# Pacing the last 14 weight loads of a hybrid decoder layer by their own landings

## The chip, the cores and the metric

The kernel runs on all 8 cores of one Trainium2 chip. Every core runs the same program on its own share of the work, and there is no exchange between the cores on the chip. The metric is the device time of the slowest core, in microseconds (us), the median of several executions. Before the change it is 445.58 us (three executions, 445.23 to 446.58).

## The reference, cut to what matters

One decoder layer over 256 tokens of width 2048, all in float32. It is a chain of large matrix products with attention between them:

```python
h = _rms(x, norm_g)
proj = h @ w_in                      # queries, keys, values, gates, indexer, merge gates
o_nsa = nsa_mixer(...) * silu(nz)    # compressed, selected and sliding-window attention
o_dsa = dsa_mixer(...) * silu(dz)    # indexer, top-k keys, attention
y = sigmoid(mg_nsa) * (o_nsa @ w_up_nsa) + sigmoid(mg_dsa) * (o_dsa @ w_up_dsa)
x = x + y @ w_out
x = x + (p @ w_ple_proj) * sigmoid(_rms(x, ple_norm_g) @ w_ple_gate)
```

The last two lines are the stage around the change. `w_ple_proj` is the embedding projection, and `w_ple_gate` is the gate.

## The kernel before, in words

Each core owns 64 tokens and one half of the output columns of most products. The tokens are few and the weights are many, so the kernel is a stream of weights: about 147 MB per core go through a ring of 14 slots in SBUF. A slot holds one chunk of 128 partitions x 2048 float32, which is 1 MB.

The loads stand in the list `LOADS`, in the order in which TensorE needs them (`BLOCKS`). Most loads carry two chunks, 2 MB, into two adjoining slots. The last ones are smaller. In order, they are:

- `out0`, `out1`: `w_out`, 8 chunks each. The last load of two chunks is called out15 here (chunks `out1` 5 and 6), and the last chunk of `out1`, 1 MB by itself, is called out17.
- `ple`: the embedding projection, one load of 1 MB.
- `ga`: the first 384 of every 512 columns of the gate, 8 loads of 0.75 MB, ga0 to ga7.
- `gb`: the other 128 columns, 5 loads of 0.5, 0.5, 0.5, 0.25 and 0.25 MB, gb0 to gb4.

SP issues all of them from one loop. Ahead of each load it waits until TensorE has used up what stood in the slot (`chunk_used`), and then it issues at once. Every slot has its own semaphore `landed[slot]`. A load spreads over the 16 DMA engines of the core, and each engine adds 1 to the semaphore when its part is in, so that a count of 16 more says that the last engine is done. `LANDING[c]` holds the slot and the count at which chunk c is there. TensorE waits for that count in `chunk(c)` before its matmuls on the chunk (the helper `own`, whose matmuls are line 888 of the profile). The issue of a load is line 299.

Behind the last load, SP issues three of the four stores of the result (line 304), each once VectorE has finished it (line 856). ACT issues the fourth (line 579). The end of the kernel is this: the last matmuls on gb, a tanh on ScalarE (line 576), two operations on VectorE (lines 853 and 856), and the stores.

Of the kernel before, what the change touches and what calls it, by code (L numbers as in the profile page):

```python
# [25 lines left out]
P = 128  # L26
# [34 lines left out]
CHUNK = 4 * N  # L61
# [5 lines left out]
START, END = {}, {}  # L67
# [5 lines left out]
RING = 14  # L73
PAIRED = range(2, N_COMMON + 16, 2)
LOADS = [(c, 2 if c in PAIRED else 1) for c in range(N_CHUNKS) if c - 1 not in PAIRED]


def _landings():

    count, of = [0] * RING, {}  # L80
    for first, n in LOADS:
        count[first % RING] += 1
        for c in range(first, first + n):
            of[c] = (first % RING, 16 * count[first % RING])
    return of


LANDING = _landings()

GATES = {"ga": (slice(0, 384), (2,) * 8), "gb": (slice(384, N), (4, 4, 4, 2, 2))}  # L90


KEY_BLOCKS = ("kc", "ks", "dk", "kw")
# [23 lines left out]
def build(nc, x_t, vec_d, p_t, w2_d, w_small, w_stream, w_gate, w_ple, out):  # L117
    ctx = ExitStack()

    def sb(name, shape, stack=None, dtype=F32):  # L120
        return (stack or ctx).enter_context(nc.sbuf_tensor(name, shape, dtype))

    def sem(name):
        return ctx.enter_context(nc.semaphore(name))

    with ctx:
# [70 lines left out]
        ple = sb("ple", [P, N])  # L197
# [49 lines left out]
        landed = [sem(f"landed{s}") for s in range(RING)]  # L247
# [23 lines left out]
        def bank_of(name, t=0):  # L271
            return (TURN[name] + t) % NACC
# [6 lines left out]
        at = 0  # L279
        for name, (cols, kts) in GATES.items():  # L280
            for i, n in enumerate(kts):
# [7 lines left out]
        @block.sync  # L289
        def _(sp):  # L290
            for c in range(2):
                sp.dma_start(hT[:, 8 * c:8 * c + 8, :], x_t[c].rearrange("p (k t) -> p k t", t=T)).then_inc(x_in[c], 16)
            for c, n in LOADS:
                if c + n > RING:

                    sp.wait_ge(chunk_used, c + n - RING)
                src, slot = sources[c], c % RING
                dst = ring[:, slot:slot + 2, :].rearrange("p c n -> p (c n)") if n == 2 else ring[:, slot, 0:src.shape[-1]]
                sp.dma_start(dst, src).then_inc(landed[slot], 16)

            for n, name, half in ((0, "ga", 0), (0, "ga", 1), (1, "gb", 0)):
                cols = GATES[name][0]
                sp.wait_ge(out_ready, n + 1)
                sp.dma_start(out[:, half * N + cols.start:half * N + cols.stop],
                             g_t[half * OWN:(half + 1) * OWN, cols]).then_inc(stored, 16)
            sp.wait_ge(stored, 64)
# [88 lines left out]
        def _(act):  # L395
# [177 lines left out]
            act.wait_ge(ss2_step, 4)  # L573
            for name, (cols, _) in GATES.items():
                act.wait_ge(chunk_used, END[name])
                s.activation(g_t[:, cols], acc[bank_of(name)][:, 0:cols.stop - cols.start], ACT.Tanh, scale=half_rstd[:, 0:1]).then_inc(g_tanh, 1)
            act.wait_ge(out_ready, 2)
            cols = GATES["gb"][0]
            act.dma_start(out[:, N + cols.start:N + cols.stop], g_t[OWN:P, cols]).then_inc(stored, 16)
# [3 lines left out]
        def _(dve):  # L583
# [266 lines left out]
            dve.wait_ge(acc_out[bank_of("ple")], TURN["ple"] // NACC + 1)  # L850
            for n, (cols, _) in enumerate(GATES.values()):
                dve.wait_ge(g_tanh, n + 1)
                v.scalar_tensor_tensor(out=g_t[:, cols], in0=g_t[:, cols], scalar=1.0, in1=ple[:, cols], op0=ALU.add,
                                       op1=ALU.mult).then_inc(g_step, 1)
                dve.wait_ge(g_step, n + 1)
                v.tensor_tensor(g_t[:, cols], g_t[:, cols], x2[:, 0, cols], ALU.add).then_inc(out_ready, 1)
# [3 lines left out]
        def _(pe):  # L860
# [20 lines left out]
            def own(name, src, kts, hook=None, per=None, width=N):  # L881

                o, kt = acc_free(name), 0
                for i, n in enumerate(per or (2,) * (kts // 2)):
                    w = chunk(START[name] + i)
                    for k in range(n):
                        for half in range(2):
                            e = mm.matmul(o[half * OWN:(half + 1) * OWN, 0:width], src[:, kt, :],  # L888
                                          w[:, (2 * k + half) * width:(2 * k + half + 1) * width], start=(kt == 0),
                                          stop=(kt == kts - 1))  # L890
                        kt += 1
                    e.then_inc(chunk_used, 1)
                    if hook:
                        hook(i)
# [264 lines left out]
            for name, hook in (("ga", during_gate), ("gb", None)):  # L1159
                cols, kts = GATES[name]  # L1160
                own(name, x2T, KD, hook, kts, cols.stop - cols.start)
# [95 lines left out]
```

## Time and profile before

| | us |
|---|---|
| median of 3 executions | 445.58 (445.23 to 446.58) |
| the profiled execution's own time | 445.37 |
| span of its slowest core, core 6 | 443.6 |
| spans of the eight cores | 440.8 to 443.6 |
| TensorE busy on core 6 | 386.9 (87%) |
| DMA from HBM on core 6 | 146.99 MB read |

The span is what the profile shows from a core's first instruction to its last. The profiled execution's own time is 1.8 us more than the span of its slowest core; that part lies outside the instructions. All times of rows are of core 6 and count from the start of its span. TensorE's 87% are no bound by themselves, since its time between matmuls depends on when weights land.

### The profile page before, as it was taken

The page shows a single profiled execution, that of the slowest core. Times are in us where ns is not written, and L with a number is a line of the kernel's source. Part 1 is how long each engine was busy: PE and PEld are TensorE (multiplying, and loading weights), DVE is VectorE, ACT ScalarE, POOL GpSimd, SP SyncE. Part 2 cuts the span into 40 slices and gives each one's busy share as a digit, 9 for nine tenths or more (in the row PEclk, how much of TensorE's full clock was granted, in tenths as well). Part 3 has the DMA queues.
Part 4 walks back from the last instruction along what each step waited for, and adds up shares of the span by engine and source line. Part 5 has one row for each costly group of instructions (what it writes and reads, how often), then busy time and mean ns, then how long its engine had stood idle before and what let it go on. Part 6 is the DMA issues. An engine that isn't in the chain of part 4 may idle for free.

```text
span 443.6 us, 4620 instructions; the slowest of 8 cores (440.8 to 443.6 us)
## 1 busy us (share of the span) xinstructions
PE 386.9 (87%) x1965; PEld 195.8 (44%) x1965; DVE 112.2 (25%) x231; ACT 87.3 (20%) x151; POOL 20.7 (5%) x49
## 2 busy tenths in 40 slices
PE   0699999969999999999999999999985758766966
PEld 0694332228843885238735854344421213222323
DVE  3915104724204221025214411331300101010101
ACT  3704011024123112123215213321200000000000
POOL 3001001000006001001010010000000000000010
PEclk9999888877888888888999999999999999899899
DMA  8999999999999999999999999999999999999993
GB/s 247 338 332 338 340 331 344 344 350 344 340 340 337 343 337 344 346 341 344 346 334 347 337 341 340 338 343 344 338 343 344 343 350 344 340 343 334 340 324 114
DMA packets 12581, 147.55 MB, mean 333 GB/s; under 512 B 1552, under 2 KB 1936, under 8 KB 3856
## 3 DMA queue, kind: packets, MB, share of 16 engines
q1 hardware_dynamic: 12048, 146.84, 97.2%
q10 hardware_dynamic: 512, 0.42, 0.3%
q8 instruction: 15, 0.25, 0.2%
q14 instruction: 6, 0.05, 0.0%
HBM read 146.99 MB, written 0.26 MB: 332 GB/s over the span
## 4 chain that ended last, share of the span: by engine, by line
PE 54%; DMA 32%; DVE 6%; issue 4%; ACT 3%; POOL 0%; DVEq 0%; ACTq 0%
DMA ring<-in_w_stream 25%; PE acc L888 22%; PE acc L907 8%; PE acc L909 7%; PE acc L908 7%; DMA ring<-in_w_gate 5%; PE acc L943 2%; PE acc L923 2%; PE aux_s L1060 2%; DMA vec<-in_vec 2%; ACT prob L543 1%; DVE x_own L604 1%; DVE w_lo L723 1%; ACT w_hi L426 1%; PE aux_t L958 1%
## 5 line engine op out<-in xcount | busy, mean ns | idle before, releaser
L888 PE MATMUL acc<-ring,h_own 128*64 128x512 f32 x576 | 146.1, 653 | 3.2 <-DMA ring<-in_w_stream 3.2
L888 PEld LDWEIGHTS acc<-ring,h_own 128*64 128x64 f32 x576 | 40.6, 146 | 85.7 <-issue 78.2
L907 PE MATMUL acc<-w_hi,hT_hi 128*128 128x512 f32 x128 | 54.3, 424 | 2.5 <-DVE w_lo L723 2.5
L723 DVE TENSOR_TENSOR w_lo<-ring,w_hi 128x2048 fp32r<-128x2048 f32 x16 | 37.6, 2348 | 74.6 <-ACT w_hi L426 74.6
L909 PE MATMUL acc<-w_lo,hT_hi 128*128 128x512 f32 x128 | 53.7, 420 | 0.0
L908 PE MATMUL acc<-w_hi,hT_lo 128*128 128x512 f32 x128 | 53.6, 418 | 0.0
L888 PE MATMUL acc<-ring,yT 128*64 128x512 f32 x128 | 32.8, 657 | 13.1 <-DMA ring<-in_w_stream 13.1
L888 PE MATMUL acc<-ring,oT 128*64 128x512 f32 x128 | 31.0, 626 | 13.4 <-DMA ring<-in_w_stream 13.4
L426 ACT ACTIVATE w_hi<-ring 128x2048 fp32r<-128x2048 f32 x16 | 30.6, 1912 | 52.9 <-PE acc L909 33.3
L907 PEld LDWEIGHTS acc<-w_hi,hT_hi 128*128 128x128 f32 x128 | 26.6, 208 | 11.8 <-issue 6.4
L908 PEld LDWEIGHTS acc<-w_hi,hT_lo 128*128 128x128 f32 x128 | 26.7, 209 | 5.4
L909 PEld LDWEIGHTS acc<-w_lo,hT_hi 128*128 128x128 f32 x128 | 26.5, 207 | 5.6
L943 PE MATMUL acc<-ring,hT 128*128 128x64 f32 x64 | 14.2, 423 | 15.1 <-DMA ring<-in_w_small 14.5
L888 PEld LDWEIGHTS acc<-ring,yT 128*64 128x64 f32 x128 | 9.3, 148 | 33.8 <-DMA ring<-in_w_stream 17.4
L888 PEld LDWEIGHTS acc<-ring,oT 128*64 128x64 f32 x128 | 8.8, 143 | 34.7 <-DMA ring<-in_w_stream 19.6
L943 PEld LDWEIGHTS acc<-ring,hT 128*128 128x128 f32 x64 | 13.8, 332 | 15.3 <-DMA ring<-in_w_small 14.5
L888 PE MATMUL acc<-ring,x2T 128*64 128x384 f32 (+1 forms) x128 | 16.2, 387 | 4.9 <-DMA ring<-in_w_gate 4.6
L819 DVE SCALAR_TENSOR_TENSOR mg_t<-mg_t,acc 128x512 f32<-128x512 f32 x4 | 2.8, 688 | 44.4 <-PE acc L888 44.4
L888 PEld LDWEIGHTS acc<-ring,x2T 128*64 128x64 f32 x128 | 7.5, 136 | 12.9 <-DMA ring<-in_w_gate 7.1
L404 ACT ACTIVATE yT<-aux_t 128x512 f32<-128x512 f32 x2 | 1.2, 597 | 50.0 <-PE aux_t L932 50.0
L830 DVE TENSOR_SCALAR x<-acc 128x512 f32<-128x512 f32 x2 | 1.4, 692 | 37.9 <-PE acc L888 37.9
L371 POOL TENSOR_TENSOR xf<-kvT,vec 128x240 f32<-128x240 f32 x8 | 7.5, 971 | 55.5 <-ACT kvT L404 55.5
(192 smaller groups left out, 245.9 us busy)
## 6 DMA issues: line engine op xcount, KB each, us to landing
ring<-in_w_stream SPq DMA_DIRECT2D x63, 2048.0 KB, 31.3
ring<-in_w_gate SPq DMA_DIRECT2D x8, 768.0 KB, 34.6
hT<-in_x_t SPq DMA_DIRECT2D x2, 1024.0 KB, 8.3
ring<-in_w_stream SPq DMA_DIRECT2D x2, 1024.0 KB, 26.9
ring<-in_w_gate SPq DMA_DIRECT2D x3, 512.0 KB, 24.6
ring<-in_w_ple SPq DMA_DIRECT2D x1, 1024.0 KB, 38.2
ring<-in_w_small SPq DMA_DIRECT2D x1, 832.0 KB, 12.8
ring<-in_w_gate SPq DMA_DIRECT2D x2, 256.0 KB, 22.9
```

The source lines that it names most:

```text
L371: g.tensor_tensor(xf[:, kv, l0:l0 + CSTR, grp * NC:(grp + 1) * NC], view[:, :, half:half + NC], vec[:, at:at + CSTR].unsqueeze(2).to_broad ...
L426: s.activation(w_hi[:, i % HI, :], ring[:, c % RING, :], ACT.Copy).then_inc(w_rounded, 1)
L543: s.activation(prob[:, br, :], prob[:, br, :], ACT.Exp, bias=neg_mx[:, br:br + 1], accum_out=rowsum[:, br + 1 if br < 2 else 3:br + 2 if b ...
L604: v.scalar_tensor_tensor(out=x_own[:, kts, :], in0=src, scalar=one, in1=x_own[:, kts, :], op0=ALU.mult, op1=ALU.add).then_inc(x_picked if ...
L723: v.tensor_tensor(w_lo[slot][:, :], ring[:, slot, :], w_hi[:, i % HI, :].bitcast(F32), ALU.subtract).then_inc(w_split, 1)
L888: e = mm.matmul(o[half * OWN:(half + 1) * OWN, 0:width], src[:, kt, :], w[:, (2 * k + half) * width:(2 * k + half + 1) * width], start=(kt ...
L907: mm.matmul(o[t][:, :], high, w_hi[:, i % HI, cols], start=(kt == 0), stop=False)
L908: mm.matmul(o[t][:, :], low, w_hi[:, i % HI, cols], start=False, stop=False)
L909: e = mm.matmul(o[t][:, :], high, w_lo[slot][:, cols], start=False, stop=(kt == KD - 1))
L923: e = mm.matmul(o[tile * NBP:(tile + 1) * NBP, 0:HID], xf[:, kv, pos, :], w[:, k * HID:(k + 1) * HID], start=(pos < 4), stop=(pos >= CLEN ...
L943: mm.matmul(o[:, t * ID:(t + 1) * ID], hT[:, kt, t * P:(t + 1) * P], w[:, kt * SMALL:kt * SMALL + ID], start=(kt == 0), stop=(kt == KD - 1))
L1060: e = mm.matmul(aux[b][half * OWN:(half + 1) * OWN, out_cols], stationary[:, half * OWN:(half + 1) * OWN], moving[half], start=starts[0], ...
```

## The change

Loads from `ple` on (14 of the 80) get a second wait ahead of their issue. `_paced()` goes back from each load over the loads before it and adds up their bytes. The first one that no longer fits into `AHEAD`, 1.5 MB, is the one whose landing on all 16 DMA engines SP now waits for. So when a load is issued, the last of the engines has at most 1.5 MB of loads (96 KB of its own) under way in front of it. Nothing else differs: the order of the loads, their sizes, their slots and the work on them stay.

The waits that this makes are:

| load | waits for the landing of | still under way in front of it |
|---|---|---|
| ple | out15 | out17: 1 MB |
| ga0 | out17 | ple: 1 MB |
| ga1 | ple | ga0: 0.75 MB |
| ga2 | ple | ga0, ga1: 1.5 MB |
| ga3 | ga0 | ga1, ga2: 1.5 MB |
| ga4 to ga7 | ga1 to ga4 | the two before it: 1.5 MB |
| gb0 | ga5 | ga6, ga7: 1.5 MB |
| gb1 | ga6 | ga7, gb0: 1.25 MB |
| gb2 | ga7 | gb0, gb1: 1 MB |
| gb3 | ga7 | gb0, gb1, gb2: 1.5 MB |
| gb4 | gb0 | gb1, gb2, gb3: 1.25 MB |

```diff
+AHEAD = 3 * 2 ** 19
+
+def _load_bytes(first, n):
+    for name, (cols, kts) in GATES.items():
+        if START[name] <= first < END[name]:
+            return kts[first - START[name]] * 2 * (cols.stop - cols.start) * P * 4
+    return n * CHUNK * P * 4
+
+def _paced():
+    behind, paced = [], {}
+    for first, n in LOADS:
+        left = AHEAD
+        for earlier, m in reversed(behind):
+            left -= _load_bytes(earlier, m)
+            if left < 0:
+                paced[first] = earlier
+                break
+        behind.append((first, n))
+    return {c: e for c, e in paced.items() if c >= FREE}
+
+FREE = START["ple"]
+PACED = _paced()
...
                 if c + n > RING:
                     sp.wait_ge(chunk_used, c + n - RING)
+                if c in PACED:
+                    sp.wait_ge(landed[PACED[c] % RING], LANDING[PACED[c]][1])
                 src, slot = sources[c], c % RING
```

## Rows read from the trace of the kernel before

**Rows 1.** The page's slices of the span, each a fortieth of it.

```profile
PE   0699999969999999999999999999985758766966
DMA  8999999999999999999999999999999999999993
GB/s 247 338 332 338 340 331 344 344 350 344 340 340 337 343 337 344 346 341 344 346 334 347 337 341 340 338 343 344 338 343 344 343 350 344 340 343 334 340 324 114
```

**Rows 2.** The chain that ended last, its end: start us, us, what.

```profile
369.73 39.72 DMA ring<-in_w_stream
409.44 0.04 issue
409.49 4.26 PE acc L888 x11
413.74 24.23 DMA ring<-in_w_gate
437.98 0.04 issue
438.02 1.99 PE acc L888 x32
...
440.76 0.29 DVE g_t L856
```

**Rows 3.** SP's instructions from 340 us on: start us, us, line, operation, count.

```profile
347.08 27.20 SPq L299 DMA_DIRECT2D ring<-in_w_stream  x6
376.40 0.33 SPq L299 DMA_DIRECT2D ring<-in_w_ple  x1
382.35 40.34 SPq L299 DMA_DIRECT2D ring<-in_w_gate  x13
437.43 4.11 SPq L304 DMA_DIRECT2D out_cols<-g_t  x3
```

**Rows 4.** The ring's instructions, 380 to 444 us: duration ns min/median/max; issue to landing.

```profile
L299 SPq DMA_DIRECT2D ring<-in_w_gate x13: 327/1657/6092, 382.3 to 416.6; - x13
...
DMA to landing us min/median/max: 22.7/28.8/35.5
```

**Rows 5.** Line 299 in 376 to 377 us, which is the load ple.

```profile
L299 SPq DMA_DIRECT2D ring<-in_w_ple x1: 328/328/328, 376.4 to 376.4; - x1
...
DMA to landing us min/median/max: 38.2/38.2/38.2
```

**Rows 6.** Line 299 in 416 to 417 us, which is the load gb4.

```profile
L299 SPq DMA_DIRECT2D ring<-in_w_gate x1: 6092/6092/6092, 416.6 to 416.6; - x1
...
DMA to landing us min/median/max: 22.7/22.7/22.7
```

**Rows 7.** TensorE from 405 us on: start us, us, operation, count, idle before.

```profile
409.49 7.07 PE L888 MATMUL acc<-ring,yT 128*64 128x512 f32 x24 [2.59 <-DMA ring<-in_w_stream]
416.38 1.89 PE L888 MATMUL acc<-ring,pT 128*64 128x512 f32 x8
418.10 1.46 PE L888 MATMUL acc<-ring,x2T 128*64 128x384 f32 x8
```

**Rows 8.** Stretches; the last two figures are DMA share (16 engines) and GB/s.

```profile
424.00:428.00 4.00, 2.70 (x17) 1.20 (x18) 0.00 (x0) 0.17 (x1) 1.15 (x4) 1.00 1.00 312
428.00:430.00 2.00, 0.80 (x6) 0.20 (x4) 0.00 (x0) 0.00 (x0) 0.00 (x0) 1.00 1.04 332
430.00:432.00 2.00, 1.30 (x8) 0.29 (x4) 0.00 (x0) 0.00 (x0) 0.00 (x0) 1.00 0.99 330
432.00:434.00 2.00, 1.55 (x10) 0.53 (x10) 0.00 (x0) 0.00 (x0) 0.00 (x0) 1.00 0.82 290
434.00:436.00 2.00, 1.89 (x16) 0.89 (x18) 0.00 (x0) 0.43 (x1) 0.00 (x0) 1.00 0.48 189
436.00:438.00 2.00, 1.77 (x29) 1.28 (x24) 1.11 (x2) 0.15 (x1) 0.00 (x0) 1.00 0.19 77
```

**Rows 9.** The tile hT in 0 to 1.12 us, its first load of 1 MB.

```profile
L292 SPq DMA_DIRECT2D hT<-in_x_t x1: 383/383/383, 0.7 to 0.7; - x1
...
DMA to landing us min/median/max: 6.5/6.5/6.5
```

**Rows 10.** The tile g_t in 441 to 444 us, the last two stores of 32 KB.

```profile
L304 SPq DMA_DIRECT2D out_cols<-g_t x1: 467/467/467, 441.1 to 441.1; - x1
L579 ACTq DMA_DIRECT2D out_cols<-g_t x1: 542/542/542, 441.1 to 441.1; - x1
...
DMA to landing us min/median/max: 1.8/2.0/2.1
```

## The prediction, made before the changed kernel ran

> **What bounds the kernel now.** I read the page's slices first [rows 1]. The DMA row stands at 9 from the second slice to the last but one, and the rate lies at 331 to 350 GB/s over nearly all of it. TensorE has slices at 5 to 8 in the last third. So the 16 DMA engines are full all the time, and the kernel is as fast as the weights come in.
>
> The chain confirms it [rows 2]. Its last 70 us consist of a load landing at 409.44 us (this is out15), 4.26 us of matmuls, a load of the gate landing at 437.98 us, 1.99 us of matmuls, and the short tail. An issue that stands long ahead in the chain only says that the load waited in the queue. Two things count then: the bytes and the time at which the *last* DMA engine delivers the last of them.
>
> The third view is SP's [rows 3, 4]. ple is issued at 376.40 us and the gate's loads from 382.35 to 416.60 us, and they land 22.7 to 38.2 us after that [rows 4, 5]. At 340 GB/s these are 8 to 13 MB of queue. gb4 is issued at 416.60 us and lands 22.7 us later, at 439.3 us [rows 6].
>
> The fourth view is the one on which the change hangs [rows 8]. The engines don't finish together. Up to 432 us the DMA share is about 1.0, then 0.82, 0.48 and 0.19. The idle part of the mean engine is 2 x 0.18 + 2 x 0.52 + 2 x 0.81 = 3.0 us up to 438 us, and nearly all of the 1.3 us from there to 439.3 us, say 1.1 (the stores run in it too). So **the mean engine is out of work 4.1 us before the last one delivers**. One lagging engine moves about 77 GB/s / (0.19 x 16) = 25 GB/s while the others idle, against 340 / 16 = 21 when all run. I assume that the lag of 4.1 us is there already at 409 us.
>
> **The change, part by part.** The waits do bind. SP reaches ple at 376.40 us [rows 3], and out15 lands at 409.44 us [rows 2]. So ple moves from 376.40 to about 409.5 us, and all 13 gate loads behind it on SP's queue move too. Behind them stand the three stores, the first at 437.43 us [rows 3]; the last load, gb4, will be issued when gb0 is in, about 4 us ahead of gb4's own landing, or about 435 us. The stores aren't delayed.
>
> *The issues themselves.* In the kernel before, an issue of a gate load takes up to 6.09 us, median 1.66 [rows 4]: the queue is full and SP stands. With a short queue each should take 0.33 us as ple's does [rows 5]. I cost this at nothing, since SP has nothing to do in that time that is on the path. If that cover were gone, SP would be late only by its 0.33 us per issue.
>
> *What TensorE needs.* ple's matmuls start at 416.38 us, because TensorE works from 409.49 to 416.5 us on out15 to out17 [rows 7]. Loads of ple up to 416.4 us cost nothing by themselves. By the figures below it lands at about 411.4 + 3.1 = 414.5 us, as before (376.40 + 38.2 = 414.6 us) [rows 5]. Past 416.4 us each us late is a us for TensorE, but only a shift of the bytes behind it carries to the end.
>
> *The stall that the change makes.* At 409.44 us, when the last engine has out15, the mean engine is 4.1 us ahead. In front of it lay one more load, out17, 1.05 MB, which takes 3.1 us at 340 GB/s. It therefore ran dry at 409.4 - 4.1 + 3.1 = 408.4 us. New bytes flow after a round trip: landing, semaphore, SP's issue, first bytes, and the way of the last completion. The trace has no load into an empty queue in this stage, so I bound it. From below by the stores of 32 KB, 1.8 to 2.1 us from issue to landing [rows 10]. From above by the first load of the kernel, 1.05 MB, 6.5 us [rows 9] less its own and its neighbour's bytes (1.1 MB, 3.2 us at 340 GB/s), which leaves 3.3 us at a time when all cores start at once. I take 2.0 us, near the store, as one load restarts with nothing else cold. The mean engine then stands still from 408.4 to 411.4 us: **+3.0 us** (+2.8 to +4.3).
>
> The first load in rows 9 gives a round trip of 3.3 us for its last engine. The Trainium skill ("DMA: Bandwidth & Descriptors", Anatomy of one DMA) fits a constant of about 2.0 us to one DMA, besides its bytes. By the page's figure the stall would be +3.0 us, and by the row of the first load +4.3 us. That is an estimate from the page, and it isn't an end of my range.
>
> *What it gives back at the end.* The 4.1 us of lag are gone, as the lagging engine has caught up during the stall: **-4.1 us**.
>
> *What lag is left.* From then on an engine can't be ahead of the last one by more than 1.5 MB, 4.6 us, less the round trip of 2.0: 2.6 us. The mean is less than half of this ahead; I take **+0.8 us** (0 to 1.3).
>
> *Windows that are too short.* A load is on time if what is under way in front of it lasts longer than the round trip and the lag of the mean engine, 2.0 + 0.8 = 2.8 us. 1.5 MB last 4.6 us, 1.25 MB 3.9, 1 MB 3.1, 0.75 MB 2.3. Only ga1 falls short, by **+0.5 us** (0 to 4.3: at 3.3 + 0.8 = 4.1 us ga0 and gb2 each lack 1.0, ga1 1.8, gb1 and gb4 0.25 each).
>
> The rest is unchanged. Matmuls from 438.02 us, tanh, VectorE and the stores follow the last landings as before [rows 2]. Sum: +3.0 - 4.1 + 0.8 + 0.5 = **+0.2 us**. Made on the profiled execution, 445.37 us, that is 445.6; the median stands 0.2 above it, so I predict **445.8 us**. The ends of the terms give -4.1 + 2.8 = -1.3 us, and +4.3 - 4.1 + 0.8 + 4.3 = +5.3 us, or 444.3 and 450.9 us.
>
> The heart of it: all bytes still have to come through the same engines at the same rate. The idle time at the end is moved to the moment at which pacing begins. It isn't removed.
>
> **The rivals.**
>
> *A, the forecast: moved idle time.* The stall and the gain at the end are of one size: 445.8 us.
>
> *B, faster: the stall is cheap.* While the leading engines stand, the lagging ones run at 25 instead of 21 GB/s [rows 8]. If the memory is what limits a full core, then what the leaders leave goes to laggards and to other cores that share the memory, and the stall costs half of its 3.0 us. The sum is then -1.3 us: 444.3 us. It decides if the neighbours' stalls fall at other times. Against it: all eight cores run the same list within 3 us, and the same rule would make the idle time at the end cheap too, so that less is to be won. The rate of 312 to 332 GB/s at a share near 1.0 just ahead of the end [rows 8] leaves some room. The Trainium skill ("HBM Reference") gives about 358 GB/s per core as the share of a full pair; the 9.4 MB behind out17 would take 26.4 instead of 27.6 us at that rate, a further -1.2 us as an estimate, and no row here shows a core holding it.
>
> *C, slower: the window is too short.* The place is SP's queue from ga0 on. If the round trip is that of the first load, 3.3 us [rows 9], and the last of 16 engines is what releases each issue, the windows of 0.75 to 1.25 MB run dry each time. It decides from a round trip of about 2.7 us. Halfway between my term and the far end the shortfalls are 2.3 us and the stall is 3.6 us: 3.6 - 4.1 + 0.8 + 2.3 = +2.6 us, so 448.2 us. For it: the engines are never empty before, so nothing in the trace shows that they refill quickly. In the first slice the rate is 247 GB/s [rows 1], though its first us are empty. Against it: loads of 1.5 MB in front, 4.6 us, make up 8 of the 14.
>
> *D, no effect at all.* Either the lag at 409 us is much smaller than at the end, so that little stalls and little is won, or what one core leaves is wholly taken by others. 445.6 us.
>
> **How the numbers follow.** A difference of 0.3%, 1.3 us, is about what a measurement of this kernel can tell from none. Chances: A 0.42, B 0.22, C 0.28, D 0.08. A spreads by a us, so a part of it falls out on the slow side (0.05) and a little of B is inside the 0.3%. Faster 0.20, same 0.47, slower 0.33. The range must hold B and C with their spread: from 443.9 (B, a little beyond its price) to 449.2 us (C, short of everything at its worst at once).
>
> **What the changed profile would show.** ple issued at about 409.5 us, 33 us later than now, and gate loads landing 4 to 8 us after issue instead of 22 to 36, each issue near 0.33 us. The DMA share falls below 1.0 between 406 and 412 us, by an area of about 3 us; at the end it stays near 1.0 until some 2 us before the last landing. If C is right, the share has further dips every few us from 414 us on, and GB/s is under 320 there. If B is right, the dip at 409 us is there and yet the last landing comes 1 us or more earlier. The prediction is wrong if the lag before the stall is not the lag of the end, or if a round trip is over 2.7 us.

## The result, and the profile after

The changed kernel takes **450.23 us** (median of 6, 448.95 to 451.59) against 445.48 us for the kernel before (median of 6). The ratio is 1.0101, interval 1.0087 to 1.0116. It is 4.7 us slower, outside my range of 443.9 to 449.2 us, and on the side of rival C.

The slowest core of the profiled execution is core 0, with a span of 449.8 us. Its own time, 451.59 us, is the longest of the six. Line 888 of before is line 920 now, and line 299 is 331. Here are the page's slices of it:

```profile
DMA  8999999999999999999999999999999999995995
GB/s 232 341 341 314 337 341 340 337 342 344 341 347 344 334 335 340 350 334 348 344 335 341 342 344 341 342 344 341 342 342 337 348 344 344 341 344 195 288 310 174
```

Up to the 36th slice the shares are those of [rows 1], and the rates average 338 GB/s against 339. Then the DMA share falls to 5 for a slice, and the rates of the last four slices are 195, 288, 310 and 174 GB/s, where they were 334, 340, 324 and 114. Between this core's span and that of core 6 before lie 6.2 us. Of these, 1.1 us are there when out15 lands (410.50 us against 409.44 [rows 2]) and 5.1 us come behind it.

The chain that ended last, core 0 of the changed kernel (start us, us, what):

```profile
371.69 38.80 DMA ring<-in_w_stream
...
410.58 6.31 DMA ring<-in_w_ple
...
416.96 6.82 DMA ring<-in_w_gate
...
423.85 7.13 DMA ring<-in_w_gate
...
431.04 6.92 DMA ring<-in_w_gate
...
438.03 6.14 DMA ring<-in_w_gate
...
444.21 1.99 PE acc L920 x32
```

In [rows 2] one long wait led from a queue that had been filled long ago to 437.98 us. Now five loads follow each other, and between them stand only 0.06 to 0.08 us of SP: each is issued when an earlier one is in on all engines. They are ple, ga1, ga4, ga7 and gb2. From the landing of out15 to that of gb2 it now takes 444.17 - 410.50 = 33.7 us. Before it took 437.98 - 409.44 = 28.5 us, for the same 9.96 MB.

The same stretch in windows (columns as in [rows 8]):

```profile
406.00:408.00 2.00, 2.00 (x12) 0.49 (x8) 0.00 (x0) 0.00 (x0) 0.00 (x0) 1.00 0.61 229
408.00:410.00 2.00, 0.24 (x2) 0.00 (x0) 0.00 (x0) 0.00 (x0) 0.00 (x0) 1.00 0.25 107
410.00:412.00 2.00, 1.46 (x8) 0.60 (x10) 0.00 (x0) 0.00 (x0) 0.00 (x0) 1.00 0.08 33
412.00:414.00 2.00, 2.00 (x12) 0.60 (x10) 0.00 (x0) 0.00 (x0) 0.00 (x0) 1.00 0.51 127
414.00:416.00 2.00, 1.91 (x10) 0.43 (x6) 0.04 (x1) 0.00 (x0) 0.00 (x0) 1.00 0.97 401
416.00:418.00 2.00, 0.97 (x6) 0.49 (x8) 1.35 (x3) 0.00 (x0) 0.00 (x0) 1.00 0.98 289
418.00:420.00 2.00, 1.60 (x10) 0.48 (x8) 0.00 (x0) 0.60 (x1) 0.00 (x0) 1.00 0.59 172
420.00:422.00 2.00, 1.46 (x10) 0.59 (x6) 0.50 (x1) 0.00 (x0) 0.00 (x0) 1.00 1.00 290
```

There are two dips. The first is the stop at ple: the mean engine is idle for 2 x (0.39 + 0.75 + 0.92 + 0.49 + 0.03) = 5.2 us. The second, at 418 to 420 us, is ga1, whose window was the shortest: 2 x 0.41 = 0.8 us. These are the figures of core 0, which has the longest stop of the eight. From 400 to 416 us the mean engine of the other cores is idle for 2.4 to 4.2 us, and that of core 0 for 5.4 us.

SP's issues of the gate in the same trace:

```profile
L331 SPq DMA_DIRECT2D ring<-in_w_gate x13: 327/328/384, 413.0 to 440.1; - x13
```

The median issue falls from 1.66 us [rows 4] to 0.33 us, and nothing is won by it.

### The profile page after: what moved, and what is told of

Same layout as the page of the kernel before. It is cut to its first block, busy times and chain, and to the rows that moved or that the text cites. A ratio compares the mean times of both kernels' runs of the same rounds, so it can differ in the third digit from the quotient of the medians.

```text
span 449.8 us, 4634 instructions; the slowest of 8 cores (442.6 to 449.8 us)
## 1 busy us (share of the span) xinstructions
PE 390.9 (87%) x1965; PEld 196.9 (44%) x1965; DVE 111.7 (25%) x231; ACT 87.3 (19%) x151; POOL 22.8 (5%) x49
## 4 chain that ended last, share of the span: by engine, by line
PE 53%; DMA 36%; issue 4%; DVE 3%; ACT 3%; POOL 0%; SPq 0%; DVEq 0%; ACTq 0%
DMA ring<-in_w_stream 25%; PE acc L920 21%; PE acc L939 7%; PE acc L941 7%; PE acc L940 7%; DMA ring<-in_w_gate 6%; PE acc L975 3%; DMA ring<-in_w_small 3%; PE acc L955 2%; PE aux_s L1092 2%; ACT prob L575 1%; DMA ring<-in_w_ple 1%; DVE w_lo L755 1%; ACT w_hi L458 1%; PE aux_t L990 1%
## 5 line engine op out<-in xcount | busy, mean ns | idle before, releaser
L920 PE MATMUL acc<-ring,oT 128*64 128x512 f32 x128 | 32.8, 657 | 12.4 <-DMA ring<-in_w_stream 12.4
L920 PE MATMUL acc<-ring,yT 128*64 128x512 f32 x128 | 31.8, 641 | 11.1 <-DMA ring<-in_w_stream 11.1
L920 PE MATMUL acc<-ring,x2T 128*64 128x384 f32 (+1 forms) x128 | 17.6, 413 | 8.8 <-DMA ring<-in_w_gate 8.6
L403 POOL TENSOR_TENSOR xf<-kvT,vec 128x240 f32<-128x240 f32 x8 | 9.5, 1227 | 56.2 <-ACT kvT L436 56.2
```

Source lines behind the costliest of these rows:

```text
L403: g.tensor_tensor(xf[:, kv, l0:l0 + CSTR, grp * NC:(grp + 1) * NC], view[:, :, half:half + NC], vec[:, at:at + CSTR].unsqueeze(2).to_broad ...
```

## The experiments

Every kernel here was timed beside the kernel before on its own chip, and only ratios are compared between chips. The medians of before are 446.17 us for the first four, 445.52 us for the next four and 448.32 us for the last four. A difference in us is the ratio less 1, times the median of before; the difference of the two medians can lie up to 0.7 us from it. Diffs are against the changed kernel unless said.

Theory *restart/window* (its first half is called stall in the first expectations): the waits cost, because a load that is issued on a landing needs a round trip, and what lies in front of it is too short for that. Rival *stop*: only the first wait costs, all later ones are free. Rival *address*: the engines, in step, collide in the memory. Rival *step*: engines in step are slower whatever the address.

**1. Only the first wait.**

```diff
-    return {c: e for c, e in paced.items() if c >= FREE}
+    return {c: e for c, e in paced.items() if c == FREE}
```

> Only ple waits (for out15); the gate loads behind it are issued as soon as their slots are free. The changed kernel was 1.01 times before, +4.7 us. Theory stall (the engines run dry once, at ple, and a restart takes over 4 us): most of the loss stays, +2.5 to +4.5 us. Theory window (the loss comes from the 13 gate waits, each of which leaves the engines too little to do): the loss is gone, -1 to +1.5 us. The DMA share should show one dip at 406 to 412 us in both cases and no further ones.

Measured: 449.34 us, ratio 1.0072 (1.0052 to 1.0091), +3.2 us. Core 2 of it, in windows:

```profile
404.00:408.00 4.00, 1.91 (x10) 0.43 (x6) 0.00 (x0) 0.00 (x0) 0.00 (x0) 1.00 0.84 309
408.00:410.00 2.00, 1.34 (x4) 0.48 (x6) 0.00 (x0) 0.00 (x0) 0.00 (x0) 0.69 0.24 102
410.00:412.00 2.00, 2.00 (x6) 0.49 (x4) 0.00 (x0) 0.00 (x0) 0.00 (x0) 0.50 0.37 119
412.00:414.00 2.00, 2.00 (x12) 0.78 (x10) 0.00 (x0) 0.00 (x0) 0.00 (x0) 0.95 1.01 348
```

One dip and no second one. The stop by itself keeps most of the loss. How much the 13 gate waits add is less sure: the changed kernel has 1.0101, its repeat in experiment 12 has 1.0081, and on this chip the changed kernel with the longer rows of experiment 4 has 1.0114. That leaves 0.4 to 1.9 us for the gate waits, against 3.2 us for the stop.

**2. 3 MB in front.**

```diff
-AHEAD = 3 * 2 ** 19
+AHEAD = 6 * 2 ** 19
```

> AHEAD is 3 MB instead of 1.5 MB, so a load is issued with up to 3 MB (9.2 us at 340 GB/s) in front of it. A lag of 4 us and a round trip of 3 to 4 us fit into that. Both theories, stall and window: no dip, ple issued at about 403 us, time within 1 us of the kernel before. If it is still 2 us or more slower, then neither holds, and the waits cost by something else.

447.45 us, ratio 1.0018 (1.0003 to 1.0033), +0.8 us (1.3 us by the medians). The loss is nearly gone, as expected.

**3 and 4. Longer rows of the gate**, in the kernel before and in the changed one.

```diff
-            "w_gate": gate_blocks(np.concatenate([wg[own, own], wg[other, own]], axis=0)),
+            "w_gate": np.pad(gate_blocks(np.concatenate([wg[own, own], wg[other, own]], axis=0)), ((0, 0), (0, 384))),
```

> The kernel before, with the rows of the gate's weights 1,536 bytes longer in HBM, so that they no longer lie 64 KB apart; the loads are the same. Theory address (the engines' reads of the gate collide in the memory, since their rows are 64 KB apart): the rate from 412 us on rises from 310 to 340 GB/s to 340 or more and the kernel is 0.5 to 2 us faster. Other theories: no difference, within 0.5 us.

> The changed kernel with the same longer rows of the gate. Theory address (pacing puts the 16 engines in step, and in step they collide on rows 64 KB apart: a share near 1.0 with only 270 to 300 GB/s): 2 to 3 us of the 4.7 us are gone. Theories stall and window: no difference to the changed kernel, within 1 us of +4.7 us.

Kernel before with it: 445.93 us, 0.9995 (0.9982 to 1.0009). Changed kernel with it: 451.41 us, 1.0114 (1.0097 to 1.0131), which is the changed kernel's 1.0101 within the intervals. The address theory falls, in the form tested: rows 64 KB apart aren't what costs.

**5. All loads paced, at 2 MB.**

```diff
-AHEAD = 3 * 2 ** 19
+AHEAD = 4 * 2 ** 19
-FREE = START["ple"]
+FREE = 0
```

> AHEAD is 2 MB and all loads are paced, not only the last 14: a load of 2 MB is issued with one load of 2 MB (6.2 us at 340 GB/s) in front of it. The lag never grows to 4 us, so it need not be caught up in one stall. Theory restart (a round trip of about 4 us, which must fit into what lies in front with the lag of the mean engine): 6.2 us is enough, the time is within 2 us of the kernel before, perhaps 1 us under it. Theory step (engines that run in step move only 600 instead of 680 GB/s per pair of cores): over 400 us that is 20 us or more slower.

451.88 us, 1.0136 (1.0107 to 1.0166), +6.1 us: far less than the 20 us of the step theory, but a miss for the restart theory too, which had at most 2 us. About 2.2 of the 6.1 us are cores that drift apart: the slowest lies 3.5 us above the mean core, against 1.3 us before. The chain of core 7:

```profile
351.99 11.59 DMA ring<-in_w_stream
...
363.65 13.14 DMA ring<-in_w_stream
...
376.85 12.27 DMA ring<-in_w_stream
```

Each leg brings two loads, 4.19 MB, which take 12.3 us at 340 GB/s. So with 2 MB, 6.2 us, in front, the long stretch runs within a few per cent of full rate. From 100 to 400 us this core moves 325 to 340 GB/s in stretches of 50 us, at a share of 1.00; core 6 of the kernel before moves 340 to 344. The step theory, in its strong form, falls.

**6. Pacing from gb0 only.**

```diff
-FREE = START["ple"]
+FREE = START["gb"]
```

> Pacing begins at gb0 instead of ple, so only the last 5 loads (2 MB) wait. gb0 has 1.5 MB (4.6 us) in front of it, not the 1 MB (3.1 us) of ple. Theory restart: dry time of the mean engine 4.1 + 4.0 - 4.6 = 3.5 us, less 2.5 us of lag given back: +1 to +2 us, of which little can be refilled so close to the end. Theory window (every gate wait costs a little): 5 of 13 waits, +0.5 us. Theory step: the rate is low only in the last 2 MB, under +0.6 us.

447.65 us, 1.0054 (1.0037 to 1.007), +2.4 us, a little over the restart theory. The slowest core's last pieces:

```profile
432.17 6.16 DMA ring<-in_w_gate
...
438.37 3.39 PE acc L920 x32
```

The same 32 matmuls took 1.99 us before [rows 2]. So up to 1.4 us of this kernel's loss is TensorE, which none of the theories had. Four cores of the eight have it here (3.1 to 3.4 us); more on it below.

**7. 2 MB in front, from ple on.**

```diff
-AHEAD = 3 * 2 ** 19
+AHEAD = 4 * 2 ** 19
```

> AHEAD is 2 MB. ple waits for out15 as in the changed kernel (so the same stop), but the gate's loads have 1.5 to 2 MB in front of them instead of 0.75 to 1.5 MB. With only the first wait the kernel was 1.0072 times before, with all waits 1.0101. If the difference is windows that are too short, this one lies at the first: +2.5 to +3.5 us. If it is something of the waits themselves, it stays at +4 to +5 us.

447.7 us, 1.0065 (1.0044 to 1.0087), +2.9 us. This is near the first wait's 1.0072 and under the changed kernel's 1.0101. It fits that the rest of the loss is windows of 1.5 MB and less, and that 0.5 MB more heals it. The times alone don't settle it, as the changed kernel's repeat has 1.0081 (1.0054 to 1.0108). In the profiles the mean engine, averaged over the cores, is idle for 0.9 us from 416 us to 4 us ahead of the end, against 2.1 us in the changed kernel.

**8. Less and less in front**: 3 MB, then 2.25 MB from ga4, 1.5 MB from gb0.

```diff
-        left = AHEAD
+        left = AHEAD if first >= START["gb"] else 9 * 2 ** 18 if first >= START["ga"] + 4 else 6 * 2 ** 19
```

> The room in front shrinks by steps: 3 MB for ple and ga0 to ga3, 2.25 MB for ga4 to ga7, 1.5 MB for gb. The lag is taken down little by little, and no wait finds the engines dry. Theory restart: no dip at 408 us, the lag at the end about half, so -0.5 to +0.8 us. If the lag at the end were worth its 4 us, this would show it as -2 us; by the argument that the bytes set the end it is worth under 1.

447.6 us, 1.0046 (1.0032 to 1.006), +2.0 us. A miss: I had expected -0.5 to +0.8, and no dip. On the slowest core the share falls to 0.77 and 0.52 from 408 to 412 us, a smaller dip than at ple in the changed kernel (0.25 and 0.08), and then the room narrows to 1.5 MB at gb, like the kernel of experiment 6. The two lose about as much. The chain's last lines show it with the matmuls at 3.66 us:

```profile
434.44 5.58 DMA ring<-in_w_gate
...
440.06 3.66 PE acc L920 x32
```

**9 and 10. One full stop, and two**, far from the end, in the place of all other waits. The diff is that of one stop; two stops are `{100: 98, 114: 112}`.

```diff
-PACED = _paced()
+PACED = {100: 98}
```

> The kernel before with one wait: the load of chunks 100 and 101 is issued only when the load before it (chunks 98 and 99) is in on all 16 engines, so nothing is in front of it. The mean engine is dry from its own end of that load until the last engine's end (the lag, 3.3 us) and one restart (R). Given back at the end is the lag, about 2 us. Theory restart with R = 4 us: +5 us. If R is 2 us, as I had taken: +3 us. If neighbours sharing the memory take up what is left free: under +2 us.

> As with one stop, and the load of chunks 114 and 115 waits in the same way for chunks 112 and 113. The lag has been taken down by the first stop, so the second costs R and the small lag that has grown again (about 1 us), with nothing given back. Theory restart with R = 4 us: 5 us over the kernel with one stop. With R = 2 us: 3 us over it. If TensorE's work hides a stop (the ring holds 14 chunks): under 1 us over it.

One stop: 453.61 us, 1.0124 (1.01 to 1.0149), +5.6 us (5.3 us by the medians). Two: 457.64 us, 1.0213 (1.019 to 1.0236), 4.0 us more. Core 6 with one stop, in windows, and then the load that was issued into empty queues:

```profile
316.00:318.00 2.00, 2.00 (x28) 1.42 (x26) 0.00 (x0) 0.00 (x0) 0.00 (x0) 1.00 0.82 279
318.00:320.00 2.00, 2.00 (x20) 0.78 (x14) 1.15 (x4) 0.00 (x0) 0.00 (x0) 1.00 0.68 270
320.00:322.00 2.00, 2.00 (x12) 0.69 (x10) 0.36 (x2) 0.45 (x2) 0.00 (x0) 1.00 0.25 107
322.00:324.00 2.00, 2.00 (x12) 0.64 (x10) 0.00 (x0) 0.69 (x1) 0.00 (x0) 1.00 0.00 0
324.00:326.00 2.00, 2.00 (x12) 0.65 (x10) 0.00 (x0) 0.00 (x0) 0.00 (x0) 1.00 0.63 221
```

```profile
L331 SPq DMA_DIRECT2D ring<-in_w_stream x1: 335/335/335, 322.8 to 322.8; - x1
...
DMA to landing us min/median/max: 10.3/10.3/10.3
```

The DMA rate between the wait's end and this landing, in 40 slices of 0.26 us:

```profile
DMA  0000000069419399369579869596997992899499
GB/s 0 0 0 0 0 0 0 0 187 624 187 62 811 125 437 437 125 187 437 250 250 499 312 187 499 187 312 187 312 374 187 312 437 62 250 312 375 125 375 437
DMA packets 174, 2.59 MB, mean 247 GB/s; under 512 B 16, under 2 KB 16, under 8 KB 16
```

This is the measurement that [rows 9, 10] could only bound. 2.10 MB with nothing in front land 10.3 us after issue, where their bytes take 6.2 us at 340 GB/s: **4.1 us more than the bytes**. The slices split this. The first eight are empty, so packets begin at 322.7 + 8 x 0.26 = 324.8 us, **2.0 us after the issue**. In the 8.3 us from there to the landing the core moves 2.59 MB, 0.49 MB more than the load itself. So the last engine is about 1.6 us behind the mean one when it delivers, and the rest, about 0.5 us, is a rate of about 310 GB/s in place of 340.

The mean engine is idle for 2 x (0.18 + 0.32 + 0.75 + 1.00 + 0.37) = 5.2 us. This is the expected lag of 3.3 us and 2.0 us until new packets. The kernel is 5.6 us slower, and its mean core 5.2 us, so the 2 us of lag that I had expected back are not in the time. TensorE works on what the ring holds until 328.0 us and then waits 5.20 us for this load, where before it waits 1.61 us at this place.

**11. 1 MB in front.**

```diff
-AHEAD = 3 * 2 ** 19
+AHEAD = 2 * 2 ** 19
```

> AHEAD is 1 MB, so a gate load has one load of 0.75 MB (2.3 us), or 0.5 to 1 MB of gb, in front of it instead of 1.5 MB. The kernel took 1.0065 times before at 2 MB and 1.0101 at 1.5 MB. Theory window: each load now lacks R + lag - 2.3, about 2.5 us or more, shared by the loads in front: 10 to 20 us slower than before. If the waits cost by their number only: about as at 1.5 MB, +5 us.

456.86 us, 1.0195 (1.0172 to 1.0219), +8.7 us. The chain of core 3:

```profile
411.10 5.42 DMA ring<-in_w_ple
...
416.60 6.71 DMA ring<-in_w_gate
...
423.38 6.52 DMA ring<-in_w_gate
...
429.97 6.29 DMA ring<-in_w_gate
...
436.33 5.59 DMA ring<-in_w_gate
...
441.98 6.57 DMA ring<-in_w_gate
...
448.60 4.22 PE acc L920 x48
```

Each of the four legs behind ple's now brings only two loads of ga, 1.57 MB, 4.6 us, in 5.6 to 6.7 us. The last leg brings gb0 and gb1, 1.05 MB, 3.1 us, in 6.6 us. With 1.5 MB in front a leg brought three in about 7. That is the window theory as it should look, at a little less than the 10 us it asked for. By the number of waits alone it would have been +5 us. About 1.2 us of the loss on this core is TensorE: at the rate of [rows 2] its last 48 matmuls take 3.0 us and not 4.22.

**12. The changed kernel again**, on the last chip.

> The changed kernel itself, beside the others on this chip. All theories: 1.008 to 1.012 times before. Its cores should lie further apart than those of before (by 4 to 7 us, not 3).

451.62 us, 1.0081 (1.0054 to 1.0108). Its cores span 446.1 to 450.0 us, 3.9 us apart, a shade less than I had expected.

No version beat the kernel before: the best paced one, with 3 MB in front, is 0.2% slower.

## Why the prediction was wrong

**What held.** The waits bind, and ple moves from 376.40 to 410.58 us. SP's issues shrink to 0.33 us, to no effect. The stores aren't held up. The bytes set the end. The round trip, the stop and the first short window came out close to their terms, when the mean of the eight cores is taken.

The prediction adds up the idle time of the mean engine. The profiles give the same sum, here as means over the eight cores of each profiled execution (us):

| term | predicted | before | changed | difference |
|---|---|---|---|---|
| the stop: idle from 400 to 416 us | +3.0 | 0.2 | 3.5 | +3.3 |
| short windows of ga: idle from 416 us to 12 us ahead of the end | +0.5 | 0.0 | 0.3 | +0.4 |
| given back: idle from 12 to 4 us ahead of the end | -4.1 + 0.8 = -3.3 | 2.7 | 1.8 | -0.9 |
| idle in the last 4 us | 0 | 3.6 | 3.7 | +0.1 |
| busy time of 12.0 MB from 400 us on (at 335 and 328 GB/s) | 0 | 35.9 | 36.6 | +0.7 |
| already later at 400 us | 0 | | | +0.4 |
| span of the mean core | +0.2 | 442.2 | 446.2 | +4.0 |
| slowest core above the mean core (changed: mean of six executions) | 0 | 1.4 | 2.3 | +0.9 |

Idle time is the part of a stretch by which the DMA share falls short of 1. At 400 us the changed kernel has 12.09 MB left and the kernel before 11.94, which is the row "already later". In the profile of experiment 12 the first three rows are 2.6, 0.8 and 1.7 us of idle time, and the rate is 327 GB/s.

**The step that failed** is "What it gives back at the end": -4.1 us, with +0.8 us of lag left. In its place the table has -0.9 us. Three things were wrong in it. First, 4.1 us was the lag of core 6, the largest of the eight; in this stretch core 6 has 3.7 us and the mean core 2.7. Second, 1.8 us of idle time remain in the changed kernel and not 0.8. With the first wait alone (experiment 1) 0.9 us remain, so about half of what remains comes with the gate waits; gb1 and gb2 with their 1.25 and 1 MB fall into this stretch. Third, the prediction took it that the bytes come "at the same rate" once the engines are busy. They don't: from 400 us on a busy engine moves its bytes at 335/16 GB/s before and at 328/16 GB/s in the changed kernel, and that takes back 0.7 of the 0.9 us. Experiment 1 tests the step without the other waits. The prediction's terms for it are +3.0 - 4.1 + 0.8 = -0.3 us, and it measured +3.2 us. Experiment 9 shows the same: 5.2 us of idle time on the core shown, and 5.6 us in the kernel's time.

**The stop at ple.** On core 0 it is 5.2 us from 406 us on and not 3.0. This isn't the round trip: packets start again 2.0 us after the issue in experiment 9. It is core 0's lag. By the prediction's own rule, lag - 3.1 + round trip, a stop of 3.3 us on the mean core means a lag of 4.4 us, near the 4.1 us that I had, and core 0's means about 6 us. The Trainium skill ("DMA: Bandwidth & Descriptors", Anatomy of one DMA) fits 2.0 us plus the bytes at 436 GB/s for DMAs issued from GpSimd. That would be 6.8 us for the 2.10 MB of experiment 9, as an estimate from the page. The run has 10.3 us with a DMA issued from SP and all eight cores loading. The measurement decides.

**The windows.** "Only ga1 falls short, by +0.5 us" was tested for the mean engine, and there the dip at ga1 is 0.8 us on core 0 and 0.4 us on the mean core. But SP waits for the last engine. This is how the last engine's time goes on core 0, read from the legs of the chain:

| leg | in front of its load | brings | at 340 GB/s | took | excess |
|---|---|---|---|---|---|
| ple | out17, 3.1 us | 2.10 MB | 6.2 us | 6.4 us | 0.2 |
| ga1 | 2.3 us | 1.57 MB | 4.6 us | 6.9 us | 2.3 |
| ga4 | 4.6 us | 2.36 MB | 6.9 us | 7.2 us | 0.3 |
| ga7 | 4.6 us | 2.36 MB | 6.9 us | 7.0 us | 0.0 |
| gb2 | 3.1 us | 1.57 MB | 4.6 us | 6.2 us | 1.6 |

The excess adds up to 4.4 us. The last engine of before beat 340 GB/s by 0.8 us (28.5 us for bytes that take 29.3 at that rate), and the two make the 5.1 us. Most of it stands in the two legs with short windows, 3.9 us. That isn't the price of these windows, though: experiment 1 has none of them and keeps 3.2 us. A part of the stop shows up only in the legs behind it, where the packets are slow (289 GB/s from 416 to 418 us). By experiments 1, 4 and 12 the gate waits are worth 0.4 to 1.9 us.

Nor do the legs give a sharp limit. In these two legs the excess and what was in front add up to 4.6 and 4.7 us, but ple's leg had 3.1 us in front and lost 0.2. With 4.6 us in front the legs of experiments 7 and 12 lie from -0.9 to +0.8 us. On the leg of ple the last engine has out17 to do while the others stand idle, so it has no pause of its own. That the others' idle time was never its own, and so couldn't be won back by it, would explain why so little came back, but it is argued and not tested.

**The slowest of eight.** I took the sum on one core. The metric takes the maximum. Over the executions of the changed kernel the mean core spans 446.1 us and the slowest is on average 2.3 us above it. In the profiled execution of before it is 1.4 us above, and on the two chips of the first eight experiments 1.35 and 1.29 us. Roughly 1 us of the 4.7 is thus that the cores drift apart. On the last chip it is less: 2.0 us above for the changed kernel and 1.7 for before, and there the ratio is smaller too. That a core which waits loses its share of the memory to others would explain the drift, but that was only argued.

**A small one.** In rival B's estimate from the page, 9.44 MB at 358 in place of 340 GB/s save 1.4 us and not 1.2. No term rests on it.

**What stays open.** At a share near 1.0 the changed kernel moves only 289 and 290 GB/s in two of the windows shown, 416 to 418 and 420 to 422 us, where before it was 312 to 332 near the end [rows 8]. The share counts the time that packets are under way, so slow packets look like full engines. Longer rows didn't change the kernel's time, and pacing everything lowered the rate by a few per cent at most. Why the packets slow down after a stop isn't settled.

## What to carry to other kernels

If a queue is filled from landings, leave more in front of a load than the 2 us that a round trip suggests, since the landing that releases it is that of the *last* engine. Here the kernel was slower by 2.0 and 0.8 to 1.0% with 1 and 1.5 MB in front, by 0.7% with 2 MB and by 0.2% with 3 MB (9.2 us). Engines that finish early were hardly a loss here, as the bytes set the end: taking their head start away moved their idle time to an earlier place, and of 3.3 us given back on paper 0.9 came. A pause of the DMA engines was paid in nearly full in the kernel's time, also when it lay over 120 us ahead of its end. The Trainium skill's rule ("DMA: Bandwidth & Descriptors", Rules for kernel authors) to issue a DMA early and wait on its semaphore late is the one that this change broke, and of the eleven experiments with a wait, all but the one at 3 MB lost at least 0.4%.

## What the runs showed of the hardware

The clock of TensorE was not in my sum. Core 4 of the changed kernel, in windows (the figure ahead of the DMA share is the granted clock):

```profile
440.00:441.00 1.00, 0.00 (x0) 0.00 (x0) 0.00 (x0) 0.00 (x0) 0.00 (x0) 0.98 0.96 346
441.00:442.00 1.00, 0.99 (x10) 1.00 (x12) 0.00 (x0) 0.00 (x0) 0.00 (x0) 0.50 0.58 212
442.00:443.00 1.00, 1.00 (x14) 1.00 (x12) 0.00 (x0) 0.00 (x0) 0.00 (x0) 0.50 0.06 20
443.00:444.00 1.00, 1.00 (x12) 1.00 (x12) 0.00 (x0) 0.00 (x0) 0.00 (x0) 0.50 0.00 0
```

and TensorE's last two pieces there:

```profile
435.29 3.73 PE L920 MATMUL acc<-ring,x2T 128*64 128x384 f32 x40 [0.48 <-DMA ring<-in_w_gate]
441.01 3.59 PE L920 MATMUL acc<-ring,x2T 128*64 128x128 f32 x32 [1.99 <-DMA ring<-in_w_gate]
```

TensorE had stood idle for 1.99 us and came back at a granted clock of 0.50, the lower of its two levels (1.2 GHz). The last 32 matmuls took 3.59 us instead of 1.99 us [rows 2]. It is a second cost of a late load, 1.6 us on a core where it strikes at the very end, and the kernels of experiments 6 and 8 have it on their slowest core (3.39 and 3.66 us). How long TensorE had waited doesn't decide it alone: core 0 of the changed kernel waited 1.78 us there and took 1.99 us, and core 7 of experiment 6 waited 2.43 us and took 1.97 us. What decides isn't shown.

The other two facts stand above: a load into empty queues has its first packets 2.0 us after SP's issue (experiment 9), and the same share of 1.0 stands beside rates from 270 GB/s (426 to 428 us on core 0 of the changed kernel) to 340.
